# One 8 KB gather per expert in place of two of 4 KB, alternating index and gate buffers, and fourteen steps of a tile summed on VectorE

**Trace summary.** One profiled execution on the slowest core, in us unless ns is written; L12 is line 12 of the kernel. 1 busy time (PEld: TensorE's weight loads), 2 busy tenths in 40 slices (PEclk: granted clock), 3 DMA queues, 4 the chain that ended last, 5 costly groups with the idle time before them and its releaser, 6 DMA issues.

```text
span 3514.7 us, 32059 instructions
## 1 busy us (share of the span) xinstructions
PE 3033.7 (86%) x7602; PEld 1297.5 (37%) x7602; DVE 2188.9 (62%) x5101; ACT 1419.0 (40%) x3904; POOL 2084.3 (59%) x2195
## 2 busy tenths in 40 slices
PE   7999777797889788979897989799979997889877
PEld 3445632342334233423342334244424442344311
DVE  2223267468557855785578658865886588456954
ACT  1221124533644364436433643364346433443332
POOL 0000045566776677667766777667766776566675
PEclk9999798999999999999999999999999999899999
DMA  5224459898999999999999999999999999899999
GB/s 204 84 79 154 134 222 347 316 379 334 409 410 395 357 410 409 389 358 409 409 390 358 409 409 390 358 403 408 397 361 392 407 385 362 318 363 398 358 401 367
DMA packets 342466, 1216.25 MB, mean 346 GB/s; under 512 B 39640, under 2 KB 40024, under 8 KB 342152
## 3 DMA queue, kind: packets, MB, share of 16 engines
q0 software_dynamic: 313344, 1140.99, 83.5%
q1 hardware_dynamic: 27904, 69.11, 5.6%
q10 hardware_dynamic: 1040, 4.19, 0.3%
HBM read 1200.28 MB, written 14.04 MB: 346 GB/s over the span
## 4 chain that ended last, share of the span: by engine, by line
PE 34%; DVE 31%; POOL 11%; DMA 9%; issue 8%; ACT 7%; DVEq 0%; ACTq 0%; SPq 0%; PEldq 0%
PE Y L841 16%; DVE big L1470 11%; POOL big L552 5%; DVE qpw L1304 4%; DMA big<-in_wv,idx_c 4%; POOL big L559 3%; PE Y L592 3%; PE S L772 3%; PE S L592 3%; DVE qpw L1301 3%; DVE h2c L1470 2%; POOL slot L559 2%; DVE work L1310 2%; DMA big<-in_wu,idx_c 2%; PE S L794 2%
## 5 line engine op out<-in xcount | busy, mean ns | idle before, releaser
L841 PE MATMUL Y<-big,diag 128*128 128x512 f32 (+1 forms) x2616 | 1299.0, 623 | 253.1 <-ACT diag L1032 164.0
L1470 DVE CUSTOM_DVE_ANT_0 big<-S,big 128x1024 f32<-128x1024 f32 x907 | 1103.6, 1224 | 559.7 <-DMA big<-in_wu,idx_c 528.9
L552 POOL DMA_INDIRECT big<-in_wu,idx_c x907 | 861.1, 949 | 568.0 <-issue 270.2
L841 PE MATMUL Y<-slot,diag 128*128 128x512 f32 (+1 forms) x1736 | 868.1, 626 | 165.8 <-ACT diag L1032 102.0
L841 PEld LDWEIGHTS Y<-big,diag 128*128 128x128 f32 (+1 forms) x2616 | 465.2, 190 | 986.0 <-issue 744.1
L559 POOL DMA_INDIRECT big<-in_wv,idx_c x654 | 621.8, 951 | 326.1 <-PE Y L841 217.8
L1008 ACT ACTIVATE gel<-dots 128x1 f32<-128x1 f32 x1088 | 219.1, 201 | 1351.7 <-DVE dots L1470 1327.0
L841 PEld LDWEIGHTS Y<-slot,diag 128*128 128x128 f32 (+1 forms) x1736 | 309.1, 191 | 651.9 <-issue 480.8
L559 POOL DMA_INDIRECT slot<-in_wv,idx_c x434 | 411.2, 948 | 217.7 <-PE Y L841 144.5
L1032 ACT ACTIVATE diag<-ident,amp 128x128 f32<-128x128 f32 x1024 | 411.2, 402 | 34.1
L1025 ACT ACTIVATE amp<-gel,gate_c 128x1 f32<-128x1 f32 x1088 | 320.6, 295 | 130.2 <-ACT gel L1008 3.4
(11 more groups left out here) (189 smaller groups left out, 2080.9 us busy)
## 6 DMA issues: line engine op xcount, KB each, us to landing
big<-in_wu,idx_c POOLq DMA_INDIRECT x907, 7.2
big<-in_wv,idx_c POOLq DMA_INDIRECT x654, 7.1
big<-in_w_in SPq DMA_DIRECT2D x8, 1024.0 KB, 11.3
big<-in_wqT SPq DMA_DIRECT2D x4, 2048.0 KB, 8.0
slot<-in_wv,idx_c POOLq DMA_INDIRECT x434, 7.2
big<-in_xT SPq DMA_DIRECT2D x9, 512.0 KB, 3.7
big<-in_x SPq DMA_DIRECT2D x9, 512.0 KB, 4.5
big<-in_mt SPq DMA_DIRECT2D x9, 512.0 KB, 5.3
```

What stands on the lines that cost most here:

```text
L552: pool.indirect_dma_start(u_ring[s], None, wu, bass.IndirectOffsetOnAxis(ap=idx_c[:, k:k + 1], axis=0)).then_inc(u_landed[s], 16)
L841: mm = pe.matmul(Y[0:w, m * 512:(m + 1) * 512], diag[:, d * P:d * P + w], v_ring[s][:, m * 512:(m + 1) * 512], start=(k == 0), stop=(k == ...
L1470: dot = dve.tensor_tensor_reduce(out=u_ring[s], in0=H[:, :], in1=u_ring[s], scale=1.0, scalar=0.0, op0=ALU.mult, op1=ALU.add, accum_out=do ...
```

**Timings so far.**

| | us |
|---|---|
| time, median of 3 runs (3517.38 to 3519.73) | 3518.34 |
| span of the profiled execution | 3514.7 |
| PE busy | 3033.7 (86%) |
| VectorE (DVE) busy | 2188.9 (62%) |
| GpSimd (POOL) busy | 2084.3 (59%) |
| ScalarE (ACT) busy | 1419.0 (40%) |
| gathers' packets, share of the 16 DMA engines' span | 83.5% |

**Computes.**

```python
def peer(x, w_query, sub_keys, w_u, w_v):
    ...
        q = (xb @ w_query).reshape(PEER_BLOCK, PEER_HEADS, 2, PEER_HALF)
        s = jnp.einsum('thcd,hcnd->thcn', q, sub_keys).astype(jnp.float32)
        sv, si = lax.top_k(s, PEER_TOPK)
        ...
        top, sel = lax.top_k(cand, PEER_TOPK)
        eidx = jnp.take_along_axis(cidx, sel, axis=-1)
        gate = jax.nn.softmax(top, axis=-1)
        a = jnp.einsum('td,thkd->thk', xb, w_u[eidx])
        a = jax.nn.gelu(a.astype(jnp.float32), approximate=False) * gate
        return jnp.einsum('thk,thkd->td', a.astype(xb.dtype), w_v[eidx])
...
    x = x + peer(rmsnorm(x, norm2_g), w_query, sub_keys, w_u, w_v)
```

**Modification.**

`w_u` and `w_v` are joined on the host to one table of 8 KB rows, and one gather per step brings both halves into a ring of seven 8 KB slots; a slot is free when PE (or VectorE) has used the `w_v` half. Indices and gates have two buffers each, taken in turn by tile, written in place by the choice; the copies are gone, and a gather waits for its quarter of the indices. In tiles 1 to 7 the steps 2, 5, ..., 41 (fourteen) go past PE: two steps later VectorE adds `amp` x the `w_v` row to `x1n`, and PE adds `x1n` to `Y` at step 46. `sam` holds the sampling part's data apart from the ring's other slots until it is kept. The dynamic DMA scratch is set to 2048.

```diff
-UN, VN, DN = 6, 5, 5
+SN, DN = 7, 5
-LEAD = 1
+QPICKS = 2 * TOPK
+SIDE = range(2, 44, 3)
+SIDE_LAG = 2
+def aside(t, k):
+    return 0 < t < LAST and k in SIDE
+DIAGS = [(t, k) for t in range(TILES) for k in range(steps_of(t)) if not aside(t, k)]
+DIAG_AT = {tk: i for i, tk in enumerate(DIAGS)}
...
-    residual, x1n_free = 16, 24
+        self.residual, self.x1n_free = 46, 50
...
+PLAN[0].residual, PLAN[0].x1n_free = 16, 24
+PLAN[LAST].residual = 16
...
-        u_ring = halves[0:2] + halves[4:7] + [h2c[:, :]]
-        v_ring = halves[2:4] + halves[7:10]
+        ring = [low[0], low[1], slot6[:, :], low[2], low[3], slot5[:, :], sam[:, :]]
+        u_ring, v_ring = [r[:, 0:D] for r in ring], [r[:, D:2 * D] for r in ring]
...
# GpSimd
-            for i in range(len(steps) + LEAD):
-                if i < len(steps):
-                    gather_u(*steps[i])
-                if i >= LEAD:
-                    gather_v(*steps[i - LEAD])
+            def gather(t, k):
+                s = (t * PICKS + k) % SN
+                if t < LAST and k % QPICKS == 0:
+                    pool.wait_ge(idx_ready, n(idx_ready))
+                if t == LAST and k == 0:
+                    pool.wait_ge(idx_ready, n(idx_ready, 5))
+                pool.wait_ge(row_free[s], n(row_free[s]))
+                pool.indirect_dma_start(ring[s], None, wuv,
+                                        bass.IndirectOffsetOnAxis(ap=idx[t % 2][:, k:k + 1], axis=0)
+                                        ).then_inc(row_landed[s], 16)
...
# TensorE, g_step
-                pe.wait_ge(v_landed[s], 16 * (use + 1))
-                pe.wait_ge(diag_ready, n(diag_ready))
+                if not aside(t, k):
+                    d = DIAG_AT[t, k] % DN
+                    pe.wait_ge(row_landed[s], 16 * (use + 1))
+                    pe.wait_ge(diag_ready, n(diag_ready))
...
-                if k == Plan.residual:
+                if k == PLAN[t].residual:
+                    if 0 < t < LAST:
+                        pe.wait_ge(sum_ready, n(sum_ready))
...
# ScalarE, g_step
-                    act.activation(gate_c[:, :], gate_n[:, :], ACT.Copy).then_inc(act_own, 1)
...
+                if aside(t, k):
+                    act.activation(amp[:, s:s + 1], gel[:, s:s + 1], ACT.Copy, scale=g[:, k:k + 1])\
+                        .then_inc(amp_ready, 1)
+                    return
...
# VectorE
-            def promote_lo(last=False):
-                half = slice(0, PICKS // 2)
-                dve.tensor_copy(idx_c[:, half], idx_n[:, half]).then_inc(dve_own, 1)
...
+            def promote(last=False):
                 dve.scalar_tensor_tensor(H[:, :], x1n, r2, g2w[:, :], ALU.mult, ALU.mult).then_inc(dve_own, 1)
...
+            def add_row(t, k):
+                s = (t * PICKS + k) % SN
+                dve.wait_ge(amp_ready, n(amp_ready))
+                dve.scalar_tensor_tensor(x1n, v_ring[s], amp[:, s:s + 1], x1n, ALU.mult, ALU.add).then_inc(dve_own, 1)
+                dve.wait_ge(dve_own, n(dve_own))
+                dve.sem_inc(row_free[s], 1)
+                if k == SIDE[-1]:
+                    dve.sem_inc(sum_ready, 1)
...
                     g_step(t, k)
+                    if aside(t, k - SIDE_LAG):
+                        add_row(t, k - SIDE_LAG)
...
# host
-        wu=a["w_u"][0],
-        wv=a["w_v"][0],
+        wuv=np.concatenate([a["w_u"][0], a["w_v"][0]], 1),
...
-    nc = bacc.Bacc("TRN2", target_bir_lowering=False, num_devices=1)
+    nc = bacc.Bacc("TRN2", target_bir_lowering=False, num_devices=1, dynamic_dma_scratch_size=2048)
```

More of the change, by code:

```diff
@@ L71, with steps_of @@
 TOPU = 10
-UN, VN, DN = 6, 5, 5
+SN, DN = 7, 5
 KVBUF = 3
-LEAD = 1
 EARLY = 1
+QPICKS = 2 * TOPK
[3 more added lines that the diff above has]
+    return 0 < t < LAST and k in SIDE
+def steps_of(t):
+    return PICKS if t < LAST else PICKS // 2
+DIAGS = [(t, k) for t in range(TILES) for k in range(steps_of(t)) if not aside(t, k)]
+DIAG_AT = {tk: i for i, tk in enumerate(DIAGS)}
 def keys_of(t):
@@ L110, in __init__ @@
         self.gate = self.top + tops
-        self.promote = self.gate + 1
         self.sample0, self.samplew = 0, 20
@@ L154, in build @@
 def build(nc, x, xT, g1T, w_in, gqk, cs, mt, mst, state, w_pool, b_poolT, scaleT, wqT, skT, g2T, g2b, lams,
-          rows01, w_out, subT, mask, mext, msam, ktc, vc, pages, wu, wv, iota,
+          rows01, w_out, subT, mask, mext, msam, ktc, vc, pages, wuv, iota,
           y_all, k_all, v_all, p_last, state_old):
@@ L176, in build @@
         work = sb("work", 4096)
-        h2c = sb("h2c", D)
+        sam = sb("sam", 2 * D)
         g2w = sb("g2w", D)
@@ L181, in build @@
         slot5 = sb("slot5", 2 * D)
+        slot6 = sb("slot6", 2 * D)
         ext = sb("ext", 2 * ROWS8 + P)
@@ L186, in build @@
         diag = sb("diag", DN * P)
[L187 to L193, removed]
+        idx = [sb("idx0", PICKS, I32), sb("idx1", PICKS, I32)]
+        gate = [sb("gate0", PICKS), sb("gate1", PICKS)]
+        dots = sb("dots", SN)
+        gel = sb("gel", SN)
+        amp = sb("amp", SN)
         iota16 = sb("iota16", TOPK)
@@ L200, in build @@
         w_out_sb = big1[:, 8192:16384].rearrange("p (c n) -> p c n", c=DC)
-        ring = [big1[:, 2048 * i:2048 * (i + 1)] for i in range(4)] + [slot5[:, :]]
-        halves = [r[:, D * i:D * (i + 1)] for r in ring for i in range(2)]
-        u_ring = halves[0:2] + halves[4:7] + [h2c[:, :]]
-        v_ring = halves[2:4] + halves[7:10]
+        low = [big1[:, 2048 * i:2048 * (i + 1)] for i in range(4)]
+        ring = [low[0], low[1], slot6[:, :], low[2], low[3], slot5[:, :], sam[:, :]]
+        u_ring, v_ring = [r[:, 0:D] for r in ring], [r[:, D:2 * D] for r in ring]
         att = maskw
@@ L245, in build @@
         QZ = diag[:, 0:P * (1 + HEADS)]
[L246 to L252, removed]
+        AZ = slot5[:, 0:P * (1 + 3 * HEADS)]
+        PT = slot5[:, P * (1 + 3 * HEADS):2 * D].rearrange("p (k n) -> p k n", k=3)
+        Ps = sam[:, 0:SW]
+        msam_sb = [sam[:, SW * g:SW * (g + 1)] for g in (1, 2)]
+        sam_kv = [low[3][:, 0:PAGES * 512], low[3][:, PAGES * 512:], low[2][:, PAGES * 512:]]
+        sam_q = low[2][:, 0:512].rearrange("p (h n) -> p h n", h=HEADS)
+        sam_o = sam[:, 0:ATT]
         add_o = e1[:, ATT:2 * ATT]
@@ L359, in build @@
         pt_ready = sem("pt_ready")
[L361 to L366, removed]
+        idx_ready = sem("idx_ready")
+        row_free = [sem(f"row_free{s}") for s in range(SN)]
+        row_landed = [sem(f"row_landed{s}") for s in range(SN)]
         dot_ready = sem("dot_ready")
@@ L374, in build @@
         gate_ready = sem("gate_ready")
+        amp_ready = sem("amp_ready")
+        sum_ready = sem("sum_ready")
         block = ctx.enter_context(nc.Block())
@@ L499, in _ @@
                 n.settle()
-            x_load(LAST)
             sp.wait_ge(add_free, n(add_free))
             sp.dma_start(add_o, sam_dram).then_inc(add_in, 16)
+            x_load(LAST)
             y_out(LAST - 1)
@@ L541, in _ @@
             n.settle()
[L543 to L563, removed]
-            for i in range(len(steps) + LEAD):
-                if i < len(steps):
-                    gather_u(*steps[i])
-                if i >= LEAD:
-                    gather_v(*steps[i - LEAD])
+            def gather(t, k):
[8 more added lines that the diff above has]
+                                        ).then_inc(row_landed[s], 16)
+            for t in range(TILES):
+                for k in range(PICKS if t < LAST else PICKS // 2):
+                    gather(t, k)
         @block.tensor
@@ L833, in g_step @@
             def g_step(t, k, w, steps):
-                use, s = divmod(t * PICKS + k, VN)
-                d = (t * PICKS + k) % DN
+                use, s = divmod(t * PICKS + k, SN)
                 if k == 0:
                     pe.wait_ge(y_free, n(y_free))
-                pe.wait_ge(v_landed[s], 16 * (use + 1))
-                pe.wait_ge(diag_ready, n(diag_ready))
[L840 to L844, removed]
-                if k == Plan.residual:
+                if not aside(t, k):
+                    d = DIAG_AT[t, k] % DN
+                    pe.wait_ge(row_landed[s], 16 * (use + 1))
+                    pe.wait_ge(diag_ready, n(diag_ready))
+                    for m in range(2):
+                        mm = pe.matmul(Y[0:w, m * 512:(m + 1) * 512], diag[:, d * P:d * P + w],
+                                       v_ring[s][:, m * 512:(m + 1) * 512],
+                                       start=(k == 0), stop=(k == steps - 1), skip_group_check=True)
+                    mm.then_inc(row_free[s] if k < steps - 1 else y_ready, 1)
+                if k == PLAN[t].residual:
+                    if 0 < t < LAST:
+                        pe.wait_ge(sum_ready, n(sum_ready))
                     for m in range(2):
@@ L1000, in a_part @@
                     act.wait_ge(gexp_in, n(gexp_in))
```

(121 more changed lines are left out.)

**Forecast.** The prediction took the kernel to be bound by its transfers in the middle of a tile; 3518 - 70 (turns) - 20 (packets) + 5 (VectorE's extra work) = 3433 us, range 3370 to 3490.

**After the run.** New time over old: 0.9771, so faster.

The changed kernel takes 3437.3 us (3429.3 to 3441.0, four runs) against 3519.0 us before: a ratio of 0.9771, 95% interval [0.9756, 0.9785]. The forecast was 3433 us with a range of 3370 to 3490. The profiled execution of after took 3440.95 us, its span is 3438.2 us.

The account below looks back on a forecast made before the run.

Parts of the forecast that it names:

- The stall at the turn of a tile: Between tiles, gathers running across the turn save 38 us at 315 instead of 409 GB/s: 8.7 us each, some 70 us.
- the halved packets: In the gathers, rows of 8 KB halve the packets: a gain of 0 to 2%, likeliest 20 us.
- the side steps: Per tile, fourteen steps move 17 us off PE, add about 17 to VectorE: worth little, 5 us extra in the sum.
- The stretch in saturation is bound by transfers: Mid-tile, DMA moves 409 GB/s without a gap; PE is busy 82.2 of 94 us and VectorE 54.6.
- The risk named: In the seven-slot ring, longer-held rows with a 19.8 us cycle give about 3,625 us; chance of slower 0.09.

**Why the prediction was right, and where its terms were not.**

The time came out as forecast (3437 us for 3433), but that it came so close was luck: three terms of the sum were off and cancelled. The stall at the turn of a tile was put at 70 us for a measured 32, the halved packets at 20 for 37, and the side steps at a cost of 5 for a gain of 28. The cause of the measured 82 us is these three gains, each measured by undoing it alone: 37 us from one gather of 8 KB rows in place of two of 4 KB, 32 us from gathers that run across the turn of a tile, and 28 us from the side steps on VectorE (16 when they are taken out of tile 7 alone). Undone together they cost 87 us, some 10 less than their sum of 97. With all three undone the kernel took 3523.7 us, 0.2% more than the kernel before.

**The stretch in saturation is bound by transfers: right.** The prediction read this from 409 GB/s without a gap and a PE and a VectorE with idle time. With gathers of 8 KB the same stretch runs at 421 GB/s, and with two gathers of 4 KB in the otherwise changed kernel it is 409 again. PE's work does not matter there: with and without the side steps PE is busy 67.6 and 79.2 of 90 us, and the rate is 421 GB/s in both.

**Halved packets, put at 20 us: the right sign, half the size.** With two gathers of 4 KB put back alone the kernel took 3475.7 us, 37 us more by the ratios. A step moves 128 x 8 KB = 1.05 MB: 2.56 us at 409 GB/s, 2.49 at 421. These 0.07 us a step are saved with nine packets fewer on each of the 16 engines (eight rows' packets and a small one), so an estimate from these rates is 8 ns a packet. Over 1088 steps that is 79 us if every step were bound by transfers; half of it arrived, because steps 46 to 125 of a tile hardly move (99.3 us before and 98.3 after for steps 46 to 81; 117.2 and 117.8 for 82 to 125). Over steps 0 to 45 of tiles 1 to 7 and the 64 steps of the last tile it is 28 us, an estimate from the same rates. Where the other 9 of the 37 us come from was not tried. A rival is GpSimd, whose time the two gathers double: with them it worked 87.4 of 90 us in the saturated stretch, so that it can hardly catch up after a stall. The prediction had no row that parts fixed from proportional cost, and put its term low in its own range of 0 to 2%. The Trainium skill, "DMA: Bandwidth & Descriptors", section Specifications, gives 512 B as the smallest transfer for line rate; by that, 4 KB and 8 KB rows would move at one rate and the transfers' part of the 37 us would be nothing. This case's traces disagree: 409 and 421 GB/s.

**The turn of the tile, put at 70 us: the mechanism was right, the size twice too large.** With the wait put back alone the kernel took 3472.5 us, 32 us more, GpSimd stood 11.70 us at the turn, and the rate fell from 377 to 303 GB/s over 30 us. The step that failed is the price: the prediction charged the whole shortfall from 315 to the saturated 409 GB/s for 38 us. But a turn without the wait does not run saturated either. The changed kernel moves 377 GB/s there. Charged up to that rate only, the 38 us give 6.2 us a turn, 50 us in all; what came back is 4 us a turn (32 over eight turns) instead of 8.7. The time in which the DMA engines stood comes nearer: over the 30 us around the first step of tile 2 their busy share rose from 0.82 to 0.96, and 0.14 of 30 us is 4.2 us, an estimate from one turn. What paces the turn now is open: VectorE is busy 22.2 of the 30 us, with the new normed rows and the copy of the old result to make, the DMA engines' busy share is 0.96, and no run parts the two.

**The side steps, put at a cost of 5 us: the step that was wrong.** Without any side steps the kernel took 3465.4 us, 28 us more by the ratios. The prediction averaged over tiles and looked at tile 2, where PE is not the limit in steps 2 to 41, and for tiles 1 to 6 the traces bear that out: 340.6 us a tile without side steps, 341.2 with them. In tile 7, however, the last tile's attention lies in these steps. Without side steps PE is busy 24 to 27 of each 30 us at a granted clock that falls from 1.00 to 0.83 and rises to 0.94, GpSimd waits 102.7 of 147 us for slots that PE has not freed, and the transfers run at 255 to 342 GB/s after the first 30 us. With fourteen steps moved to VectorE the stretch takes 128.6 instead of 147.1 us, at 354 to 382 GB/s. Side steps in tile 7 alone give the full gain (3438.4 us); in tiles 1 to 6 alone the kernel takes 3452.0 us. The sign was in the page before, in the GB/s of the span's 40 slices: the 35th, which lies in tile 7, moves 318, less than any other after the eighth. A look at steps 0 to 45 of tile 7 in that kernel shows 326 GB/s, with PE busy 126.7 of 150 us (the last three columns are granted clock, DMA share and GB/s):

```profile
GB/s 204 84 79 154 134 222 347 316 379 334 409 410 395 357 410 409 389 358 409 409 390 358 409 409 390 358 403 408 397 361 392 407 385 362 318 363 398 358 401 367
...
2966.00:3116.00 150.00, 126.73 (x322) 53.65 (x322) 77.96 (x156) 68.10 (x189) 84.84 (x91) 0.90 0.89 326
```

The 18.6 us of tile 7, less what tiles 1 to 6 give back, do not fill the 28 us; some 11 to 14 us appear only in executions that were not profiled, and their place stays open. Taking the side steps out of tile 7 alone cost 16 us, near the 18.6; the rest of the 28 is not explained. The residual, which the change adds at step 46 instead of 16, moved together with the side steps and was not tried alone.

**The risk named, that a joined row holds its slot longer:** if it is there, it is small. With the three gains undone, what was left of the change (the joined slots, the buffers written in place, the small scratch) cost some 6 us, not the 107 us of the case the prediction described. That the joined slots are what costs them was not tried.

**What to carry to other kernels.**

Price the removal of a stall by the time in which the limiting engine really stood, or by the rate that the next limit allows in that stretch, not by the saturated rate: here the turn ran at 377 and not at 409 GB/s with the stall gone, and the term measured under half of what had been written. Read the last tile, or any tile with other work in it, by itself; a relief that by the traces is worth nothing in six tiles gave its gain in the seventh. When an edit changes two things, here the packets and GpSimd's time, its price is that of both. A sum that comes out right is no proof of its terms: undoing each part alone showed 37, 32 and 28 us where 20, 70 and -5 had been written.

**What the runs showed of the hardware.**

- A gather of 128 rows kept GpSimd busy 944 to 953 ns with rows of 4 KB (before, and with all three parts undone) and 944 to 952 ns with rows of 8 KB (without side steps): its cost did not depend on the row's length. With the side steps in, both came a little higher, 958 to 963 ns with 4 KB and 959 to 988 ns with 8 KB; why was not tried. Back to back, the pause between two gathers was 0.30 us.
- Rows of 4 KB came at 409 GB/s and rows of 8 KB at 421 GB/s in saturation: 409 in three kernels with the one, 420 to 421 in five with the other.
- When the side steps thinned PE's work in the saturated stretch from 79.2 to 67.6 of 90 us, its granted clock went from 0.98 to 0.89 (1.00 is the upper of its two levels, 2.4 GHz; the value is the mean of a stretch), and the mean matmul of the page from 623 to 633 ns, with no loss of time there. In the eight kernels the same stretch shows 0.86 to 0.89 in the four with side steps in it and 0.98 to 1.00 in the four without.
- VectorE's multiply-and-add of a 128 x 1024 row took 1.28 us, close to the 1.22 us of the dot product from which it had been priced.
